# The inverse square root of a group norm, moved from ScalarE to GpSimd as a power

## The diff under test

The step `pv` on ScalarE now only moves the scaled sum, with the small constant added, from PSUM to SBUF. GpSimd raises it to the power -0.5 in place and raises the semaphore for which VectorE waits. The prices and the order of the scheduler stay as they were.

```diff
+    mhalf = sb("mhalf", [128, 1], F32)
...
+            elif k == "pv":
+                ncol = width(st[1])
+                if num(*st) == 0:
+                    pool.wait_ge(s("setup"), 1)
+                for i in range(len(parts(st[1]))):
+                    pool.wait_ge(*emptied(st, i))
+                pool.tensor_tensor(out=SQ[:, 0:ncol], in0=SQ[:, 0:ncol], in1=mhalf[:, 0:1].broadcast_to([128, ncol]),
+                                   op=ALU.pow).then_inc(s("px"), 1)
...
-                    act.activation(out=SQ[:, c], in_=ps(st, i)[:, 0:c.stop - c.start], func=AF.Ln, scale=1.0 / 64,
+                    act.activation(out=SQ[:, c], in_=ps(st, i)[:, 0:c.stop - c.start], func=AF.Identity, scale=1.0 / 64,
                                    bias=geps[:, 0:1]).then_inc(empty(st, i), 1)
-                for i in range(len(parts(p))):
-                    act.wait_ge(*emptied(st, i))
-                act.activation(out=SQ[:, 0:ncol], in_=SQ[:, 0:ncol], func=AF.Exp, scale=-0.5).then_inc(s("px"), 1)
...
+        dve.memset(mhalf[:], -0.5)
```

## What the kernel has to compute

```python
    y, s_wkv_new = wkv7_scan(r4, decay.reshape(hs), k4, v4, -kk, kk * a4, s_wkv)
    mu = jnp.mean(y, axis=-1, keepdims=True)
    var = jnp.mean(jnp.square(y - mu), axis=-1, keepdims=True)
    y = (y - mu) * lax.rsqrt(var + GN_EPS)
    y = y * ln_x_g.reshape(...) + ln_x_b.reshape(...)
    y = y + jnp.sum(r4 * k4 * r_k, axis=-1, keepdims=True) * v4
    o_r = y.reshape(B, T, C).astype(dt) * jax.nn.silu(z_rg)
```

## Where the time went without the edit

| | |
|---|---|
| time, median of 3 runs | 2087.69 us (2084.4 to 2187.51) |
| span of the profiled execution, slowest core | 2083.0 us (all cores 2070.7 to 2083.0) |
| PE busy | 1739.0 us (83%) |
| VectorE (DVE) busy | 1211.1 us (58%) |
| ScalarE (ACT) busy | 1061.3 us (51%) |
| GpSimd (POOL) busy | 164.7 us (8%), 213 instructions |
| chain that ended last | PE 51%, DVE 18%, ACT 15%, issue 14% |
| share of the scheduled full units | 16 norms, from 797 to 1586 us |

### Profiler output for the unedited kernel

One profiled execution on the slowest core, in us unless ns is written; L12 is line 12 of the kernel. 1 busy time (PEld: TensorE's weight loads), 2 busy tenths in 40 slices (PEclk: granted clock), 3 DMA queues, 4 the chain that ended last, 5 costly groups with the idle time before them and its releaser, 6 DMA issues.

```text
span 2083.0 us, 60814 instructions; the slowest of 8 cores (2070.7 to 2083.0 us)
## 1 busy us (share of the span) xinstructions
PE 1739.0 (83%) x22959; PEld 935.9 (45%) x22959; DVE 1211.1 (58%) x2516; ACT 1061.3 (51%) x1980; POOL 164.7 (8%) x213
## 2 busy tenths in 40 slices
PE   1686788688888898888888888879767999999998
PEld 1353445354444454444444454445433444444443
DVE  2364777587667767778777768686853112212233
ACT  3678666867686565565656565655541110110122
POOL 1000000000000001101010101020202111110000
PEclk9798999799989999999999999999877999999999
DMA  9213101310121120312122131212123555544342
GB/s 203 72 33 102 33 12 23 95 31 13 24 42 24 32 43 12 63 22 53 32 42 43 32 53 32 43 32 53 18 46 66 97 97 98 98 83 73 98 156 110
DMA packets 65860, 121.49 MB, mean 58 GB/s; under 512 B 39973, under 2 KB 40206, under 8 KB 62302
## 3 DMA queue, kind: packets, MB, share of 16 engines
q0 software_dynamic: 24512, 72.91, 21.3%
q1 hardware_dynamic: 41070, 44.70, 7.0%
HBM read 177.10 MB, written 13.47 MB: 91 GB/s over the span
## 4 chain that ended last, share of the span: by engine, by line
PE 51%; DVE 18%; ACT 15%; issue 14%; DMA 2%; DVEq 1%; ACTq 0%; POOL 0%; SPq 0%; POOLq 0%
PE pb L938 13%; PE pb L1143 11%; PE pb L1176 6%; PE pb L1154 5%; PE pb L875 2%; ACT L1402 2%; DVE s_ARENA L1779 2%; PE pb L1021 1%; PE pb L868 1%; DVE s_ARENA L1751 1%; ACT s_ARENA L1304 1%; PE pb L1001 1%; DMA s_ARENA<-xprev 1%; ACT s_ARENA L1206 1%; DVE s_ARENA L1641 1%
## 5 line engine op out<-in xcount | busy, mean ns | idle before, releaser
L938 PE MATMUL pb<-s_hTB,s_WB 128*128 128x512 bf16 x1536 | 404.9, 397 | 1.1 <-issue 0.8
L1143 PE MATMUL pb<-s_hTB,s_WB 128*128 128x512 bf16 x1024 | 227.5, 380 | 5.7 <-DVEq L1492 5.7
L938 PE MATMUL pb<-s_HA,s_WB 128*128 128x512 bf16 x768 | 209.3, 404 | 1.9 <-DVE s_shc L1547 1.9
L1807 DVE TENSOR_TENSOR s_ARENA<-pb,s_ARENA 128x512 f32<-128x512 f32 (+1 forms) x96 | 48.2, 516 | 274.7 <-PE pb L1154 274.7
L1429 ACT ACTIVATE s_ARENA<-pb 128x512 f32<-128x512 f32 (+1 forms) x96 | 40.6, 458 | 304.0 <-PE pb L1143 304.0
L938 PEld LDWEIGHTS pb<-s_hTB,s_WB 128*128 128x128 bf16 x1536 | 129.9, 100 | 140.3 <-issue 20.6
L674 POOL DMA_DIRECT2D s_WB<-w_in x106 | 56.7, 536 | 1389.3 <-PE pb L868 742.3
L1641 DVE CAST s_ARENA<-pb 128x512 bf16<-128x512 f32 x160 | 109.7, 686 | 79.3 <-PE pb L1040 78.6
L1143 PEld LDWEIGHTS pb<-s_hTB,s_WB 128*128 128x128 bf16 x1024 | 99.1, 98 | 120.5 <-issue 7.7
L1021 PE MATMUL pb<-s_ARENA 64*64 64x128 bf16 x1536 | 107.0, 235 | 44.5 <-DVE s_ARENA L1641 13.4
L1304 ACT CAST s_ARENA<-pb 128x512 bf16<-128x512 f32 x192 | 110.4, 584 | 51.8 <-PE pb L1022 51.1
(11 more groups left out here) (256 smaller groups left out, 3530.4 us busy)
## 6 DMA issues: line engine op xcount, KB each, us to landing
s_WB<-w_in POOLq DMA_DIRECT2D x106, 512.0 KB, 5.2
s_ARENA<-xprev SPq DMA_DIRECT2D x8, 1024.0 KB, 11.9
s_ARENA<-xown SPq DMA_DIRECT2D x8, 1024.0 KB, 6.2
s_hTB<-xown SPq DMA_DIRECT2D x8, 1024.0 KB, 6.2
yp<-s_hTB SPq DMA_DIRECT2D x16, 512.0 KB, 2.6
s_ARENA<-wout POOLq DMA_DIRECT2D x11, 512.0 KB, 6.0
s_ARENA<-swkv SPq DMA_DIRECT2D x8, 512.0 KB, 4.7
o_wkvs<-s_ARENA SPq DMA_DIRECT2D x8, 512.0 KB, 7.2
```

The lines of the kernel that those rows point to most:

```text
L938: i = pe.matmul(ps(key)[:, 0:PT], lhsT=wt[:, kc, :], rhs=HT[p // 2][:, kc, cols(p)], start=(kc == 0), stop=(kc == 15))
L1143: i = pe.matmul(ps(st, h)[:, 0:PT], lhsT=wt[:, kc, :], rhs=hTB[:, kc, cols(h)], start=(kc == 0), stop=(kc == 15))
```

## A guess before measuring

The prediction took the dependence between in-order engines (matmul, eviction, next matmul) as the bound. Of 97 us added wait, half absorbed, 48 remained, less 3.8 of table loads: 2088 + 44 = 2132 us, range 2076 to 2250.

## Measured

New time over old: 1.626, so slower.

The changed kernel took 3399.35 us (median of 4 executions, 3394.89 to 3494.27) against 2086.05 us before: 1.626 times as long, 95% interval 1.614 to 1.638. That ratio is of fast executions alone; in the longest of the four one die had a lower granted clock (0.737). The span of the profiled execution grew from 2083.0 to 3395.9 us, 1313 us more, and all eight cores show it (spans 3385.6 to 3395.9 us).

The account below looks back on a forecast made before the run.

Parts of the forecast that it names:

- the price of a power on GpSimd: In the norm of each of 16 units: a power over 512 columns on GpSimd, estimated at 6.7 us.
- The factor of seven: In the norm: a power on GpSimd taken as seven times its product, which costs at least 0.95 us for 512 columns.
- half of the wait absorbed: At VectorE's multiplication in the norm: other units' work moves into half of the 97 us added wait, leaving 48 us.
- The place: VectorE's multiplication in the norm: it already waits for Exp in 9 of 16 units, so added time reaches it directly.
- The gains: On ScalarE in the norm: 16 Exp removed, 10.2 us, and at most 3 table loads before the Ln, 3.8 us.
- The prediction's other case: In the norm: GpSimd's power at its product's rate, 0.95 us replacing 0.64, handover lost in idle time; about 2083 us.

## Looking back

### Why the prediction was wrong

The direction was right: slower. The forecast was 2132 us, 2076 to 2250; it took 3399 us.

**The step that failed: the price of a power on GpSimd.** The prediction took seven times GpSimd's product, 6.7 us for 512 columns, since the kernel before had no row for a power. It takes 82.4 us for 512 columns and 84.6 for 528. A product in its place took 1.48 us for 512 columns in seven of eight units and 1.03 us in the eighth, so the power costs 56 to 80 times a product of the same shape. This is the main cause of the measured time: the 16 powers take 1336 us, the VectorE instruction that needs the result waits 1303 us more than before, and the span of the kernel is 1313 us longer. With a product in the power's place, all else as in the change, the kernel took 2088.3 us, 1.003 times the time before; so neither the handover between engines nor GpSimd's queue has a part worth naming. With the columns varied from unit to unit the power took 160 ns for each column, down to 1.66 us for 8 columns. The factor of seven had no row behind it, and no run here shows how many steps a power takes; in place of 16 x 6.7 us the term measured 16 x 83.5 us.

The Trainium skill, "GPSIMD Engine Reference", section 3.1 (Elementwise — side-by-side cycle accounting), puts a two-input addition of 2048 fp32 columns at 4497 ns, 2.2 ns a column. The product here is near that figure: 1.06 us for 528 columns in seven of eight units, 2.0 ns a column, and 1.48 us for 512 columns in seven of eight, 2.9 ns. The power, in the same instruction form, is far from it: 160 ns.

**The second step that failed: half of the wait absorbed.** The prediction read VectorE's idle 221 of 803 us, in the stage of the 16 norms, as room into which other units' work could move. With seven products in a row on GpSimd instead of one, 8.1 to 9.1 us in each unit and so near the predicted wait, 119 us of added delay made the kernel 109 us longer: about 92% came through. In the changed kernel, less the 10 us of Exp that went, it is 1313 of 1326 us. VectorE's idle time was no reserve against a wait in its own fixed order: during one power it executed nothing for 84.64 us, and instructions that have nothing to do with the norm started right behind the multiplication. The price weighs far more than the half. With the right price and the prediction's half, the sum would have been about 2088 + 0.5 x 1326 = 2750 us, far outside the range; with 6.7 us for a power and nothing absorbed it would have been about 2088 + 97 - 4 = 2181 us, inside it.

**What held.** The place: VectorE already waited at this multiplication in 9 of 16 units, 2.5 us each, so the new duration lay on the path from its first microseconds. The gains stayed small: the Exp went (10.2 us) and six table loads (125 before, 119 after, on the profiled cores; 7.7 us, where the prediction allowed for at most three), but no net gain shows, as the kernel with the product, whose 16 products take 20 us, is 0.3% slower than before. The prediction's other case, a power at the price of a product, came to 2083 us; with a product in the power's place the kernel took 2088 us.

**What a later multiplication could not have hidden.** The 16 powers take 1336 us, and the whole stage of these units lasted 789 us before (797 to 1586 us). So a later place for the multiplication in VectorE's list could hide a part at most, since GpSimd alone would need longer than the stage; this follows from the two numbers and was not run. That a busy GpSimd also holds up others was seen with powers of 31 us whose results nobody waited for, beside Ln and Exp on ScalarE as before: the kernel took 129 us more, and PE's wait for blocks that GpSimd builds behind the powers grew from 4.7 to 121.9 us. In the changed kernel that wait is 4.8 us. A power in VectorE's hands was not tried.

### What to carry to other kernels

The speed of an engine on one operation need not carry over to another, even in the same instruction form (here 1.03 to 1.48 us for a product and 82.4 us for a power): price an operation that the profile has no row for by one small run, or give the forecast a range that admits a factor of a hundred. Before you move work to an engine that looks idle, multiply the new duration by the count and hold it against the length of the stage (here 1336 us against 789): a busy share of 8% is room only for work that fits. In a kernel with fixed orders, take a new wait at full price unless the row at that place shows slack there.

### What the runs showed of the hardware that was not expected

A power on GpSimd costs 160 ns for each column, in this form, whatever the number of rows (81.94 us for 1 row of 512, 82.40 for 128) and for exponent 1 as for -0.5 (82.39 and 82.40 us). Why a column takes so long no run here shows. The first power in the changed kernel is no longer than the others, 82.40 us at 801 us and again in later units of 512 columns, so a first call has no visible price of its own. The Trainium skill, "GPSIMD Engine Reference", section 2.1 (Instruction dispatch), tells of about 6 us for code loaded ahead of a first call; here the first power started 0.2 us behind the end of the ScalarE instruction that released it (L1360, start 800.4 us, 0.67 us long), and no such gap is seen.

VectorE's multiplication behind the power (128 rows of 512 or 528 fp32 columns, two inputs in SBUF) was slowed where a product ran on GpSimd beside it. In all eight units of 512 columns GpSimd's product for the diagonal blocks starts 0.5 us behind the multiplication, and the multiplication takes 2.95 to 2.96 us; in the eight units of 528 columns no product starts beside it, and it takes 0.77 us. The first unit of each kind, from two stretches of the timeline:

```profile
883.73 2.95 DVE L1718 SCALAR_TENSOR_TENSOR s_ARENA<-s_ARENA,s_pvec 128x512 f32<-128x512 f32 x1 [79.18 <-POOL s_ARENA L737]
884.21 1.91 POOL L727 TENSOR_TENSOR s_ARENA<-s_I,s_SMP 128x1024 bf16<-128x1024 bf16 x1
...
1033.35 0.77 DVE L1718 SCALAR_TENSOR_TENSOR s_ARENA<-s_ARENA,s_pvec 128x528 f32<-128x528 f32 x1 [85.89 <-POOL s_ARENA L737]
```

The number of columns is not the reason: with a product in the power's place none of the 16 multiplications takes more than 0.77 us. Over the eight units this is 8 x 2.2 = 18 us, a small part of the 1313 us. What the two instructions contend for no run here shows.
